# Rows of reciprocals behind the windowed attention, a new order in a recurrence, and output projections in rounded parts

## The chip, the cores and the metric

The kernel runs on one core of a Trainium2 chip. It computes two layers of a trunk for 512 latent tokens and 128 context tokens (1024 features, 640 tokens in five tiles of 128) from inputs in device memory. The metric is the device time of one execution in microseconds (us); lower is better. The engines are TensorE (PE, matrix products into PSUM; PEld loads its stationary operand), VectorE (DVE), ScalarE (ACT), GpSimd (POOL) and SyncE (SP, which issues the transfers). Each works through its own queue in order, and they wait for each other by semaphores.

## The reference

Layer 0 mixes by a gated linear recurrence beside a differential attention, layer 1 by a windowed attention with a sink logit. Each mixer ends in an output projection, a residual sum and a layer norm; then come routed experts. Cut to the three places of this change:

```python
def step(S, inp):                         # recurrence, chunks of 16 tokens, two directions, four heads
    ...
    o = einsum('bhcd,bhde->bhce', q_dec, S) + einsum('bhcs,bhse->bhce', scores, vc)
    S_new = exp(b_end)[..., None] * S + einsum('bhsd,bhse->bhde', kc * exp(b_end - b), vc)
...
p = softmax(concatenate([s_loc, s_ctx, sink], -1))          # windowed attention, 16 heads
out = einsum('..qk,..kd->..qd', p_loc, v) + einsum('..qk,..kd->..qd', p_ctx, v_ctx)
...
out = einsum('ble,ed->bld', mixed, w_out)                   # output projection of both layers
y = layer_norm(ALPHA * y + gate * out, ln_g, ln_b)
```

## The kernel before

The program is a row of phases, each a block with one hand-written queue per engine; a block ends when all its queues have ended. The order of the work is the order in which the functions are called in each queue. Three phases are touched.

**Recurrence** (`phase_hgrn`). Four heads, ten steps each: five token tiles, alternately of the forward and the backward direction. A step on TensorE: `products` makes the outer product of keys and values (L1056, into one of two banks) and then the products inside the tile (L1064, L1067); `before` of the next step makes its scores (L1040, L1042) and transposes its keys (L1046); in steps 4 to 9 `modulation` multiplies eight weight tiles of a vector for later (L234, two buffers, loaded by SP at L751); `states` reads the four states of the step for the output (L1079). On VectorE `update` masks the scores (L964) and makes the four new states one after the other (L974); before them it waits for the outer product and, through the semaphore `inter`, for the reads of the step before. Between the updates VectorE and ScalarE prepare the next head (VectorE L909 to L941, ScalarE L793 to L820). ScalarE's copy of the transposed keys (`turned`, L845), which the next outer product needs, stands in ScalarE's queue behind that work. At a head's start ScalarE copies the output of the head before out of PSUM (L824, L825) once its last states are read, squares it (L829), and goes on with sigmoids (L793). The four states of a tile and direction have eight slots, four per parity of the step.

**Windowed attention** (`phase_attention_odd`). Eight pairs of heads with five query tiles each, 40 steps. A latent tile looks at two tiles of context keys and up to three latent ones, so its scores are 512 or 640 wide; those of the context tile are 128 wide. TensorE per step: scores of the next step (L1576), value products of the step before (L1601), transposes of this step's probabilities (L1588). VectorE: sum and reciprocal of the row sums (L1666, L1667), scaling of both heads' probabilities (L1670), masked scores with their maxima for the next step (L1652, L1655), copy of the output of the step before (L1683), copy of the fifth transposed tile (L1677). ScalarE: exponentials of the next step (L1622, L1625), copies of this step's transposes (L1633).

**Output projection and norm** (`phase_residual_norm` with `which` 0, once per layer). The weights lie in four slots of 256 columns. TensorE goes through the four slots and, inside, the five token tiles, eight f32 products each (L1767). VectorE waits for the gate rows and the five residual tiles, which SP loads at the phase's start (L1724, L1734), then multiplies and adds each result (L1827, L1830); when all 20 are done it takes the statistics (L1797).

Of the kernel before, what the change touches and what calls it, by code (L numbers as in the profile page):

```python
# [641 lines left out]
def phase_hgrn(k, a):  # L642
# [89 lines left out]
    with nc.Block() as block:  # L732
# [169 lines left out]
        def _(dve):  # L902
# [55 lines left out]
            def update(h, s):  # L958
# [70 lines left out]
        def _(pe):  # L1029
# [17 lines left out]

            def products(h, s):

                g = STEPS * h + s  # L1050
                x, dn, n, t = step(h, s)
# [4 lines left out]
                nc.tensor.matmul(k.bank(6 + s % 2), khT[:, s % 2, :], vblk[:, s % 2].rearrange("p j n -> p (j n)"),  # L1056
                                 start=True, stop=True).then_inc(S["u"], 1)
                pe.wait_ge(S["and"], g + 1)
# [54 lines left out]
            mean_square(HEADS - 1, 0)  # L1113
            mean_square(HEADS - 1, 1)
# [389 lines left out]
def phase_attention_odd(k, a):  # L1504
# [9 lines left out]
    probT = k.at(12800, 2560).rearrange("p (b m n) -> p b m n", b=2, m=2)  # L1514
    sink, negsink = k.at(15360, 16), k.at(15376, 16)
    top, negm, rsum, esink, rinv = (k.at(15392 + 80 * j, 80) for j in range(5))
    N = CHUNKS * TILES
    S = {n: k.sem(f"ao_{n}") for n in ("v_in", "mask_in", "sink_in", "qk", "max", "small", "exp", "gap", "esink", "scaled",
                                       "turned", "copied_act", "copied_dve", "pv", "out", "sink_neg")}
# [26 lines left out]
    with nc.Block() as block:  # L1546
# [13 lines left out]
        def _(pe):  # L1560
# [30 lines left out]
            def pv(j):  # L1591
# [50 lines left out]
        def _(dve):  # L1642
            c = Chain(k, dve, "ao_dve")

            def maxima(j):
# [15 lines left out]

            def scale(j):
# [3 lines left out]
                c.link(nc.vector.tensor_tensor(r, rsum[:, 2 * j:2 * j + 2], esink[:, 2 * j:2 * j + 2], ALU.add))  # L1666
                c.link(nc.vector.reciprocal(r, r))  # L1667
# [32 lines left out]
def phase_residual_norm(k, a, l, which):  # L1700
# [4 lines left out]
    S = {n: k.sem(f"ln_{n}_{tag}") for n in ("rows_in", "affine_in", "done", "read", "stats", "lnvar", "rstd", "shift",  # L1705
                                             "normed", "scaled", "ready", "out", "mixed", "fold")}
    y_in = [k.sem(f"ln_y_in{t}_{tag}") for t in range(TILES)]
# [9 lines left out]
    last_norm = l == DEPTH - 1 and which == 1  # L1717
    next_mod, next_scale, next_shift = (k.mod[l], SC2, SH2) if which == 0 else (k.mod[1], SC1, SH1)
    with nc.Block() as block:
        @block.sync  # L1720
# [35 lines left out]
        def _(pe):  # L1756
            if which == 1:
                return
            for s in range(4):
                n = base + s  # L1760
                pe.wait_ge(k.w_landed[n % WSLOTS], 16 * (n // WSLOTS + 1))
                for t in range(TILES):
                    g = s * TILES + t
                    if g >= 8:
                        pe.wait_ge(S["read"], g - 7)
                    for c in range(KC):
                        last = nc.tensor.matmul(k.bank(g % 8)[:, 0:UNIT], k.mx[:, c, t * P:(t + 1) * P],  # L1767
                                                k.wst[n % WSLOTS][:, c, :], start=(c == 0), stop=(c == KC - 1))
                    last.then_inc(S["done"], 1)

        @block.scalar
        def _(act):
            for t in range(TILES):
                act.wait_ge(S["stats"], t + 1)
# [9 lines left out]
        def _(dve):  # L1784
# [23 lines left out]
            def affine(t):  # L1808
                if last_norm and t >= 0:
# [3 lines left out]
                    nc.vector.tensor_tensor(k.y[:, t, :], k.y[:, t, :], ln_b, ALU.add).then_inc(S["ready"], 1)  # L1813

            if not last_norm:
                fold()
            dve.wait_ge(S["rows_in"], 32)
            if which == 0:
                for t in range(TILES):
                    dve.wait_ge(y_in[t], 16)  # L1820
                for s in range(4):
                    for t in range(TILES):
                        g = s * TILES + t
                        cols = slice(s * UNIT, (s + 1) * UNIT)
                        dve.wait_ge(S["done"], g + 1)
                        x = tmp[:, g % 2, 0:UNIT]
                        nc.vector.tensor_tensor(x, k.bank(g % 8)[:, 0:UNIT], gate_rows[:, t // LAT_TILES, cols],  # L1827
                                                ALU.mult).then_inc(S["read"], 1)
# [590 lines left out]
```

## Time and profile before

| | us |
|---|---|
| median of 3 runs (2580.96 to 2584.09) | 2583.82 |
| the profiled execution | 2587.97 |
| its span, first to last instruction | 2586.2 |
| TensorE busy | 2097.0 (81%) |
| VectorE busy | 1607.6 (62%) |
| ScalarE busy | 1271.7 (49%) |

Times inside the trace count from the span's start. Busy shares are means over phases with different limits: the experts alone hold TensorE at nearly 100% in two long stretches, while the recurrence and the attentions leave every engine idle for a part of each step. So the phases are read one by one. An f32 matrix product shows as two records; one of the rounded type as one.

### The profile page before, as it was taken

To read this page: it belongs to the slowest core of one execution; us is meant where nothing else is said; L and a number is where in the kernel's file an instruction comes from. 1 tells how busy PE (TensorE), PEld (TensorE's weight loads), DVE (VectorE), ACT (ScalarE), POOL (GpSimd) and SP (SyncE) were. 2 spreads that over 40 slices of the span, in tenths; PEclk is the share of its full clock that TensorE was granted. 3 is DMA by queue.
4 is the path that set the end of the run, shared out by engine and by line. 5 is a ranking of instruction groups with operands and counts; after the bars stand their busy time and mean duration, and the time that the engine had idled before them with its cause. 6 is when DMAs were issued, how large, how long until landed. Compare 5 with 4: busy or idle time off the path is not lost. (4 is left out here: it accounts for less than half of the span.)

```text
span 2586.2 us, 30167 instructions
## 1 busy us (share of the span) xinstructions
PE 2097.0 (81%) x11080; PEld 1470.5 (57%) x11080; DVE 1607.6 (62%) x2127; ACT 1271.7 (49%) x1411; POOL 259.2 (10%) x262
## 2 busy tenths in 40 slices
PE   4999787856773499999999297678844999999990
PEld 2989755524563366666666154456733666666660
DVE  2222355537426588888888321776365888888884
ACT  2111243215412478777777400464124787777773
POOL 0000021110000022111120001000000121111200
PEclk7999888869895799999999699899957999999995
DMA  6553133331104799999998522001047999999984
GB/s 236 174 190 97 43 104 103 125 106 40 57 0 177 279 381 391 381 390 379 385 386 304 183 90 65 15 1 58 1 177 272 387 390 382 389 372 391 383 310 159
DMA packets 180727, 565.78 MB, mean 219 GB/s; under 512 B 19014, under 2 KB 56420, under 8 KB 177548
## 3 DMA queue, kind: packets, MB, share of 16 engines
q1 hardware_dynamic: 174476, 543.37, 56.1%
q0 software_dynamic: 6144, 20.98, 3.5%
q8 instruction: 68, 1.11, 0.2%
q14 instruction: 39, 0.32, 0.0%
HBM read 531.40 MB, written 32.92 MB: 218 GB/s over the span
## 5 line engine op out<-in xcount | busy, mean ns | idle before, releaser
L2252 DVE TENSOR_TENSOR low<-raw,high 128x2048 fp32r<-128x2048 f32 x288 | 654.2, 2285 | 61.3 <-ACT high L2178 61.2
L2178 ACT CAST high<-raw 128x2048 fp32r<-128x2048 f32 x288 | 551.1, 1915 | 162.5 <-PE psum L2129 152.2
L2127 PE MATMUL psum<-high,rows_split 128*80 128x512 f32 x1024 | 409.2, 400 | 13.0 <-DVE low L2252 13.0
L2128 PE MATMUL psum<-low,rows_split 128*80 128x512 f32 x1024 | 404.6, 395 | 0.0
L2129 PE MATMUL psum<-high,rows_split 128*80 128x512 f32 x1024 | 400.9, 392 | 0.0
L2252 DVE TENSOR_TENSOR low<-memory,high 128x2048 fp32r<-128x2048 f32 x96 | 219.5, 2286 | 20.0 <-ACT high L2178 20.0
L2178 ACT CAST high<-memory 128x2048 fp32r<-128x2048 f32 x96 | 183.1, 1907 | 70.0 <-PE psum L2129 66.9
L2127 PEld LDWEIGHTS psum<-high,rows_split 128*80 128x80 f32 x1024 | 152.2, 149 | 95.4 <-DVE low L2252 15.4
L2127 PE MATMUL psum<-high,hid_split 128*80 128x512 f32 x512 | 202.9, 396 | 0.0
L2129 PEld LDWEIGHTS psum<-high,rows_split 128*80 128x80 f32 x1024 | 152.5, 149 | 87.2 <-issue 1.4
L2128 PE MATMUL psum<-low,hid_split 128*80 128x512 f32 x512 | 201.7, 394 | 0.0
L2129 PE MATMUL psum<-high,hid_split 128*80 128x512 f32 x512 | 200.0, 391 | 0.0
L2128 PEld LDWEIGHTS psum<-low,rows_split 128*80 128x80 f32 x1024 | 152.5, 149 | 76.6 <-issue 1.1
L1767 PE MATMUL psum<-memory 128*128 128x256 f32 x640 | 140.2, 382 | 1.4 <-PEq L1328 0.7
L1767 PEld LDWEIGHTS psum<-memory 128*128 128x128 f32 x640 | 122.6, 192 | 18.7 <-issue 1.8
L2078 POOL TENSOR_TENSOR memory<-memory 128x1 f32<-128x1 f32 x32 | 51.4, 1608 | 751.0 <-ACT memory L2208 751.0
L1622 ACT ACTIVATE area<-area 128x512 f32<-128x512 f32 (+2 forms) x80 | 56.0, 701 | 115.9 <-DVE area L1655 115.6
L415 PE MATMUL psum<-memory,area 128*128 128x128 f32 x96 | 20.7, 354 | 100.0 <-PEq L160 50.2
L2129 PEld LDWEIGHTS psum<-high,hid_split 128*80 128x80 f32 x512 | 75.8, 148 | 42.6
L2127 PEld LDWEIGHTS psum<-high,hid_split 128*80 128x80 f32 x512 | 75.7, 148 | 40.4
L540 PE MATMUL psum<-h_high,in_high 128*128 128x320 f32 x384 | 90.4, 316 | 10.1 <-DVE in_low L596 10.1
L2128 PEld LDWEIGHTS psum<-low,hid_split 128*80 128x80 f32 x512 | 75.8, 148 | 38.9
(295 smaller groups left out, 3353.0 us busy)
## 6 DMA issues: line engine op xcount, KB each, us to landing
raw<-in_w_exp_gate SPq DMA_DIRECT2D x64, 2048.0 KB, 11.3
raw<-in_w_exp_down SPq DMA_DIRECT2D x48, 2048.0 KB, 11.9
raw<-in_w_exp_up SPq DMA_DIRECT2D x32, 2048.0 KB, 12.0
memory<-in_w_exp_up SPq DMA_DIRECT2D x32, 2048.0 KB, 12.2
memory<-in_w_exp_down SPq DMA_DIRECT2D x16, 2048.0 KB, 12.0
area<-in_w_mod SPq DMA_DIRECT2D x24, 1024.0 KB, 5.7
memory<-in_w_mod SPq DMA_DIRECT2D x32, 768.0 KB, 4.4
memory<-in_w_in_even SPq DMA_DIRECT2D x16, 1024.0 KB, 7.7
```

What stands on the lines that cost most here:

```text
L415: nc.tensor.transpose(k.bank(c % 2)[:, t * P:(t + 1) * P], k.y[:, t, c * P:(c + 1) * P], k.ident)
L540: last = nc.tensor.matmul(k.bank(2 * part + e % 2)[:, 0:HALF], w, x[:, c, part * HALF:(part + 1) * HALF], start=(c == 0 and w is wh and x ...
L1622: nc.scalar.activation(p, p, ACT.Exp, bias=negm[:, u:u + 1], accum_out=rsum[:, u:u + 1]).then_inc(S["exp"], 1)
L1767: last = nc.tensor.matmul(k.bank(g % 8)[:, 0:UNIT], k.mx[:, c, t * P:(t + 1) * P], k.wst[n % WSLOTS][:, c, :], start=(c == 0), stop=(c == ...
L2078: nc.gpsimd.tensor_tensor(v["tick"][:, 4 + q:5 + q], v["iota"][:, 0:1], v["iota"][:, 0:1], ALU.add)
L2127: nc.tensor.matmul(out, x, high[:, c, :], start=(h == 0 and c == 0), stop=False)
L2128: nc.tensor.matmul(out, x, low[:, c, :], start=False, stop=False)
L2129: last = nc.tensor.matmul(out, lo, high[:, c, :], start=False, stop=(h == 1 and c == 3))
L2178: nc.scalar.copy(dst, raw).then_inc(S["high"], 1)
L2252: nc.vector.tensor_tensor(out, raw, high, ALU.subtract).then_inc(S["low"], 1)
```

## The change

Three parts. In the recurrence, `products` is cut into `outer` and `inside`. The states of a step are read one step later, at the end of the next step; those of a head's last step are read between the next head's first outer product and its inside products. The updates wait for the reads of four steps before. In the windowed attention the probabilities stay unscaled: the transposes wait for the exponentials, VectorE takes the next step's maxima before this step's reciprocals, TensorE brings the reciprocals to rows (a product of the reciprocal column, repeated 64 times, with the identity, one for each head, into free columns of the output's bank), and VectorE copies those rows out and multiplies the output by them. In the output projections ScalarE rounds the attention output and the weights to a short type (the high parts), VectorE subtracts to get the low parts, and TensorE adds up three products, high by high, low by high and high by low, 512 columns wide.

```diff
@@ phase_hgrn, update @@
-                if g:
-                    dve.wait_ge(S["inter"], g)
+                if g >= 4:
+                    dve.wait_ge(S["inter"], g - 3)
@@ phase_hgrn, TensorE @@
-                    products(h, s)
+                    outer(h, s)
+                    if s == 0 and h:
+                        states(h - 1, STEPS - 1)
+                    inside(h, s)
...
-                    states(h, s)
+                    if s:
+                        states(h, s - 1)
...
+            states(HEADS - 1, STEPS - 1)
@@ phase_attention_odd, TensorE: turn, pv @@
-                    pe.wait_ge(S["scaled"], 2 * j + m + 1)
+                    pe.wait_ge(S["exp"], 2 * j + m + 1)
...
+                pe.wait_ge(S["inverse"], j + 1)
+                for m in range(2):
+                    nc.tensor.matmul(k.bank(6)[DH * m:DH * m + DH, P:2 * P],
+                                     rinv[:, 2 * j + m:2 * j + m + 1].broadcast_to([P, DH]), k.ident, start=True, stop=True)
@@ phase_attention_odd, VectorE @@
-                for m in range(2):
-                    p = prob[:, j % 2, m, 0:width(j)]
-                    nc.vector.tensor_scalar(p, p, rinv[:, 2 * j + m:2 * j + m + 1], None, ALU.mult).then_inc(S["scaled"], 1)
...
-                nc.vector.tensor_copy(k.mx[:, i, t * P:(t + 1) * P], k.bank(6)[:, 0:P]).then_inc(S["out"], 1)
+                nc.vector.tensor_copy(inverse_rows, k.bank(6)[:, P:2 * P]).then_inc(S["moved"], 1)
+                dve.wait_ge(S["moved"], j + 1)
+                nc.vector.tensor_tensor(k.mx[:, i, t * P:(t + 1) * P], k.bank(6)[:, 0:P], inverse_rows,
+                                        ALU.mult).then_inc(S["out"], 1)
...
-                scale(j)
                 if j + 1 < N:
                     maxima(j + 1)
+                inverse(j)
@@ phase_residual_norm, TensorE @@
+            for s in range(2):
                 for t in range(TILES):
...
                     for c in range(KC):
+                        pe.wait_ge(S["w_high"], PIECES * s + c // 2 + 1)
+                        nc.tensor.matmul(out, mix_high[:, c, tok], w_high[:, s, :, c, :], start=(c == 0), stop=False)
+                    pe.wait_ge(S["mix_low"], t + 1)
+                    for c in range(KC):
+                        nc.tensor.matmul(out, mix_low[:, c, tok], w_high[:, s, :, c, :], start=False, stop=False)
+                    for c in range(KC):
+                        pe.wait_ge(S["w_low"], PIECES * s + c // 2 + 1)
+                        last = nc.tensor.matmul(out, mix_high[:, c, tok], w_low[:, pair(s), :, c, :], start=False,
+                                                stop=(c == KC - 1))
@@ phase_residual_norm, ScalarE @@
+                round_mixed(0)
+                for piece in range(PIECES):
+                    round_weights(0, piece)
+                for t in range(1, TILES):
+                    round_mixed(t)
+                for piece in range(PIECES):
+                    round_weights(1, piece)
@@ phase_residual_norm, VectorE @@
+            if which == 0:
+                low_mixed(0)
+                for piece in range(PIECES):
+                    low_weights(0, piece)
             if not last_norm:
                 fold()
             dve.wait_ge(S["rows_in"], 32)
             if which == 0:
                 for t in range(TILES):
                     dve.wait_ge(y_in[t], 16)
-                for s in range(4):
+                for s in range(2):
                     for t in range(TILES):
...
+                        if s == 0 and t + 1 < TILES:
+                            low_mixed(t + 1)
+                            low_weights(1, t)
                         dve.wait_ge(S["done"], g + 1)
```

`round_mixed` and `round_weights` are one ScalarE copy of 1024 columns each (five tiles of the attention output, two halves of four weight pieces), `low_mixed` and `low_weights` one VectorE subtraction of the same size.

Where the order of instructions moves: TensorE's queue at the end of the first head of the recurrence, in the kernel before (L234 is the last modulation, L1079 the reads of the states, L1056 the outer product, L1064 the inside product).

```order
L234 MATMUL psum<-memory 2x384 x8
L1079 MATMUL psum<-area,memory 128x32 x4
L1056 MATMUL psum<-memory 128x512
L1064 MATMUL psum<-memory,area 128x128
L1067 MATMUL psum<-memory,area 128x4x16
```

The same place in the change (L1083 reads the states, L1055 is the outer product, L1068 the inside product).

```order
L234 MATMUL psum<-memory 2x384 x8
L1083 MATMUL psum<-area,memory 128x32 x4
L1055 MATMUL psum<-memory 128x512
L1083 MATMUL psum<-area,memory 128x32 x4
L1068 MATMUL psum<-memory,area 128x128
L1071 MATMUL psum<-memory,area 128x4x16
```

A second group of reads stands between the outer product and the inside product; the first group now belongs to the step before the last.

VectorE's queue in a wide step of the windowed attention before (L1666 sum, L1667 reciprocal, L1670 scaling, L1652 and L1655 maxima of the next step, L1683 output, L1677 fifth tile).

```order
L1666 TENSOR_TENSOR area<-area 128x2
L1667 RECIPROCAL area<-area 128x2
L1670 TENSOR_SCALAR area<-area 128x640 x2
L1652 ISA area<-psum,area 128x640
L1652 ISA area 128x1
L1655 SCALAR_TENSOR_TENSOR area<-area 128x1
L1652 ISA area<-psum,area 128x640
L1652 ISA area 128x1
L1655 SCALAR_TENSOR_TENSOR area<-area 128x1
L1659 TENSOR_TENSOR area<-area 128x2
L1683 COPY memory<-psum 128x128
L1677 COPY area<-psum 128x2x128
```

The same step in the change (L1664 and L1667 maxima, L1678 sum, L1680 reciprocal, L1693 rows of reciprocals, L1695 multiplied output).

```order
L1664 ISA area<-psum,area 128x640
L1664 ISA area 128x1
L1667 SCALAR_TENSOR_TENSOR area<-area 128x1
L1664 ISA area<-psum,area 128x640
L1664 ISA area 128x1
L1667 SCALAR_TENSOR_TENSOR area<-area 128x1
L1671 TENSOR_TENSOR area<-area 128x2
L1678 TENSOR_TENSOR area<-area 128x2
L1680 RECIPROCAL area<-area 128x2
L1693 COPY area<-psum 128x128
L1695 TENSOR_TENSOR memory<-psum,area 128x128
L1687 COPY area<-psum 128x2x128
```

The two scalings are gone, the maxima stand first, and the output takes a second instruction.

## Rows read from the trace of the kernel before

**Rows 1.** Windows: us, busy time and count per engine, granted clock, DMA share, GB/s.

```profile
250.00:300.00 50.00, 50.00 (x427) 50.00 (x426) 14.24 (x21) 4.35 (x3) 0.00 (x0) 1.00 0.07 22
309.00:545.00 236.00, 179.20 (x1032) 115.53 (x1032) 122.88 (x286) 86.31 (x148) 41.80 (x42) 0.81 0.36 114
950.00:1350.00 400.00, 398.55 (x1860) 259.80 (x1859) 344.60 (x209) 310.31 (x235) 76.12 (x72) 1.00 1.02 383
1626.00:1795.00 169.00, 128.48 (x1200) 93.57 (x1200) 128.59 (x497) 100.63 (x280) 0.00 (x0) 0.95 0.03 6
```

**Rows 2.** Timeline, output projections: start, length, instruction, idle before and its releaser.

```profile
691.73 70.88 PE L1767 MATMUL psum<-memory 128*128 128x256 f32 x320 [0.71 <-PEq L1328]
704.06 0.42 DVE L1827 TENSOR_TENSOR memory<-psum,area 128x256 f32<-128x256 f32 x1 [11.86 <-PE psum L1767]
...
1795.06 69.31 PE L1767 MATMUL psum<-memory 128*128 128x256 f32 x320 [0.66 <-PEq L1546]
1808.38 0.42 DVE L1827 TENSOR_TENSOR memory<-psum,area 128x256 f32<-128x256 f32 x1 [12.85 <-DMA area<-y_rows]
```

**Rows 3.** Costliest groups of the page: busy us, mean ns, idle before.

```profile
L2252 DVE TENSOR_TENSOR low<-raw,high 128x2048 fp32r<-128x2048 f32 x288 | 654.2, 2285 | 61.3 <-ACT high L2178 61.2
L2178 ACT CAST high<-raw 128x2048 fp32r<-128x2048 f32 x288 | 551.1, 1915 | 162.5 <-PE psum L2129 152.2 <-DMA raw<-in_w_exp_up 8.7 <-DMA raw<-in_w_exp_gate 1.3
```

**Rows 4.** Timeline of the windowed attention, two wide steps, and the next head pair.

```profile
1677.32 1.35 PE L1576 MATMUL psum<-area 64*128 64x384 f32 x8 [0.98 <-DVE area L1652]
1678.61 0.16 DVE L1666 TENSOR_TENSOR area<-area 128x2 f32<-128x2 f32 x1 [0.75 <-ACT area L1625]
1679.94 0.81 DVE L1652 CUSTOM_DVE_ANT_0 area<-psum,area 128x640 f32<-128x640 f32 x1
1680.54 1.31 PE L1588 MATMUL psum<-memory,area 128*128 128x128 f32 x10
1681.79 1.13 PE L1576 MATMUL psum<-area 64*128 64x256 f32 x8
1682.85 1.05 ACT L1633 COPY area<-psum 128x512 f32<-128x512 f32 x2
1683.95 1.31 PE L1601 MATMUL psum<-area 128*64 128x128 f32 x20 [1.03 <-ACT area L1633]
1685.20 1.31 PE L1588 MATMUL psum<-memory,area 128*128 128x128 f32 x10
...
1698.50 0.16 DVE L1666 TENSOR_TENSOR area<-area 128x2 f32<-128x2 f32 x1 [0.76 <-ACT area L1625]
```

**Rows 5.** VectorE's groups by line: busy us, mean ns, idle before.

```profile
L1670 DVE TENSOR_SCALAR area<-area 128x512 f32<-128x512 f32 (+2 forms) x80 | 34.2, 470 | 1.4
L1683 DVE COPY memory<-psum 128x128 f32<-128x128 f32 x40 | 11.4, 285 | 2.4 <-PE psum L1601 2.4
```

**Rows 6.** Line 974, the updates: idle before it, and who waited for it (us, times).

```profile
  PE psum L1056: 90.2, 40
...
  PE psum L1079: 7.6, 13
```

**Rows 7.** Timeline of the recurrence: a chain in step 7, then a head's end.

```profile
412.61 1.10 PE L1056 MATMUL psum<-memory 128*128 128x512 f32 x2
416.21 0.46 ACT L820 COPY area<-area 128x320 f32<-128x320 f32 x1 [4.58 <-DVE area L933]
416.88 1.13 PE L1056 MATMUL psum<-memory 128*128 128x512 f32 x2 [0.45 <-ACT memory L845]
...
428.25 1.08 PE L1079 MATMUL psum<-memory 128*128 128x32 f32 x8
429.16 1.10 PE L1056 MATMUL psum<-memory 128*128 128x512 f32 x2
432.84 0.25 ACT L845 COPY memory<-psum 128x128 f32<-128x128 f32 x1
433.14 1.13 PE L1056 MATMUL psum<-memory 128*128 128x512 f32 x2 [0.20 <-ACT memory L845]
```

More of the change, by code:

```diff
@@ L1046, in before, with outer @@
                 nc.tensor.transpose(k.bank(4)[:, 0:P], x.kh[:, tile], k.ident).then_inc(S["kt"], 1)
-            def products(h, s):
+            def outer(h, s):
                 g = STEPS * h + s
-                x, dn, n, t = step(h, s)
                 pe.wait_ge(S["kht"], g + 1)
@@ L1057, in products, with inside @@
                                  start=True, stop=True).then_inc(S["u"], 1)
+            def inside(h, s):
+                g = STEPS * h + s
+                x, dn, n, t = step(h, s)
                 pe.wait_ge(S["and"], g + 1)
@@ L1515, in phase_attention_odd @@
     sink, negsink = k.at(15360, 16), k.at(15376, 16)
+    inverse_rows = k.at(15800, P)
     top, negm, rsum, esink, rinv = (k.at(15392 + 80 * j, 80) for j in range(5))
     N = CHUNKS * TILES
-    S = {n: k.sem(f"ao_{n}") for n in ("v_in", "mask_in", "sink_in", "qk", "max", "small", "exp", "gap", "esink", "scaled",
+    S = {n: k.sem(f"ao_{n}") for n in ("v_in", "mask_in", "sink_in", "qk", "max", "small", "exp", "gap", "esink", "summed", "inverse", "moved",
                                        "turned", "copied_act", "copied_dve", "pv", "out", "sink_neg")}
@@ L1665, in scale @@
                 dve.wait_ge(S["esink"], j + 1)
-                c.link(nc.vector.tensor_tensor(r, rsum[:, 2 * j:2 * j + 2], esink[:, 2 * j:2 * j + 2], ALU.add))
-                c.link(nc.vector.reciprocal(r, r))
-                for m in range(2):
-                    p = prob[:, j % 2, m, 0:width(j)]
-                    nc.vector.tensor_scalar(p, p, rinv[:, 2 * j + m:2 * j + m + 1], None, ALU.mult).then_inc(S["scaled"], 1)
+                nc.vector.tensor_tensor(r, rsum[:, 2 * j:2 * j + 2], esink[:, 2 * j:2 * j + 2], ALU.add).then_inc(S["summed"], 1)
+                dve.wait_ge(S["summed"], j + 1)
+                nc.vector.reciprocal(r, r).then_inc(S["inverse"], 1)
             def copy(j):
@@ L1705, in phase_residual_norm @@
     S = {n: k.sem(f"ln_{n}_{tag}") for n in ("rows_in", "affine_in", "done", "read", "stats", "lnvar", "rstd", "shift",
-                                             "normed", "scaled", "ready", "out", "mixed", "fold")}
+                                             "normed", "ready", "out", "mix_high", "mix_low", "w_high", "w_low")}
     y_in = [k.sem(f"ln_y_in{t}_{tag}") for t in range(TILES)]
@@ L1718, in phase_residual_norm, with pair @@
     next_mod, next_scale, next_shift = (k.mod[l], SC2, SH2) if which == 0 else (k.mod[1], SC1, SH1)
+    PIECES = KC // 2
+    def pair(s):
+        return (base + 2 * s) % WSLOTS // 2
+    if which == 0:
+        views = "p (s u c n) -> p s u c n"
+        raw = k.at(k.WST, 8192).rearrange(views, s=2, u=2, c=KC)
+        mix_high, mix_low = (k.rounded(f"{n}_{tag}", at, 5120).rearrange("p (c n) -> p c n", c=KC)
+                             for n, at in (("mix_high", 0), ("mix_low", k.MX)))
+        w_high, w_low = (k.rounded(f"{n}_{tag}", at, 8192).rearrange(views, s=2, u=2, c=KC)
+                         for n, at in (("out_high", 8192), ("out_low", k.WST)))
     with nc.Block() as block:
@@ L1765, in _ @@
                         pe.wait_ge(S["read"], g - 7)
+                    pe.wait_ge(S["mix_high"], t + 1)
+                    tok, out = slice(t * P, (t + 1) * P), k.bank(g % 8)
                     for c in range(KC):
-                        last = nc.tensor.matmul(k.bank(g % 8)[:, 0:UNIT], k.mx[:, c, t * P:(t + 1) * P],
-                                                k.wst[n % WSLOTS][:, c, :], start=(c == 0), stop=(c == KC - 1))
+                        pe.wait_ge(S["w_high"], PIECES * s + c // 2 + 1)
[7 more added lines that the diff above has]
+                                                stop=(c == KC - 1))
                     last.then_inc(S["done"], 1)
@@ L1772, in _, with round_mixed, round_weights @@
         def _(act):
+            def round_mixed(t):
+                tok = slice(t * P, (t + 1) * P)
+                nc.scalar.copy(mix_high[:, :, tok], k.mx[:, :, tok]).then_inc(S["mix_high"], 1)
+            def round_weights(s, piece):
+                for n in (base + 2 * s, base + 2 * s + 1):
+                    act.wait_ge(k.w_landed[n % WSLOTS], 16 * (n // WSLOTS + 1))
+                cs = slice(2 * piece, 2 * piece + 2)
+                nc.scalar.copy(w_high[:, s, :, cs, :], raw[:, pair(s), :, cs, :]).then_inc(S["w_high"], 1)
+            if which == 0:
+                round_mixed(0)
[5 more added lines that the diff above has]
+                    round_weights(1, piece)
             for t in range(TILES):
@@ L1813, in affine, with low_mixed, low_weights @@
                     nc.vector.tensor_tensor(k.y[:, t, :], k.y[:, t, :], ln_b, ALU.add).then_inc(S["ready"], 1)
+            def low_mixed(t):
+                tok = slice(t * P, (t + 1) * P)
+                dve.wait_ge(S["mix_high"], t + 1)
+                nc.vector.tensor_tensor(mix_low[:, :, tok], k.mx[:, :, tok], mix_high[:, :, tok],
+                                        ALU.subtract).then_inc(S["mix_low"], 1)
+            def low_weights(s, piece):
+                cs = slice(2 * piece, 2 * piece + 2)
+                dve.wait_ge(S["w_high"], PIECES * s + piece + 1)
+                nc.vector.tensor_tensor(w_low[:, pair(s), :, cs, :], raw[:, pair(s), :, cs, :], w_high[:, s, :, cs, :],
+                                        ALU.subtract).then_inc(S["w_low"], 1)
+            if which == 0:
+                low_mixed(0)
+                for piece in range(PIECES):
+                    low_weights(0, piece)
             if not last_norm:
@@ L1820, in _ @@
                     dve.wait_ge(y_in[t], 16)
-                for s in range(4):
+                for s in range(2):
                     for t in range(TILES):
                         g = s * TILES + t
-                        cols = slice(s * UNIT, (s + 1) * UNIT)
+                        cols = slice(s * NS, (s + 1) * NS)
+                        if s == 0 and t + 1 < TILES:
+                            low_mixed(t + 1)
+                            low_weights(1, t)
                         dve.wait_ge(S["done"], g + 1)
-                        x = tmp[:, g % 2, 0:UNIT]
-                        nc.vector.tensor_tensor(x, k.bank(g % 8)[:, 0:UNIT], gate_rows[:, t // LAT_TILES, cols],
+                        x = tmp[:, g % 2, 0:NS]
+                        nc.vector.tensor_tensor(x, k.bank(g % 8), gate_rows[:, t // LAT_TILES, cols],
                                                 ALU.mult).then_inc(S["read"], 1)
```

5 lines of the change are left out of this document (1 added, 4 removed).

## The prediction

> **What bounds the kernel now.** I read three stages, first each stage's window, then what each engine waits for inside it. In the recurrence (309 to 545 us) TensorE is busy for 179.2 us, VectorE for 122.9 and ScalarE for 86.3 at a granted clock of 0.81 [rows 1]: nobody is full, so waits set the time. In the windowed attention (1626 to 1795 us) TensorE and VectorE are both busy for 128 to 129 of 169 us [rows 1]: a loop through several engines. In the two output projections one line of TensorE runs without a gap, 70.88 and 69.31 us [rows 2]: there TensorE itself is the bound.
>
> **Output projections.** Now 160 products of 256 columns take 320 records, two per product, in 69.31 us: 0.433 us a product, 3.47 us for a token tile and a quarter of the output [rows 2]. The changed stage has 2 halves x 5 tiles x 24 rounded products of 512 columns. Their price: the expert stage issues 1860 matmuls, nearly all of 512 columns and of this rounded type, in 400 us, 0.215 us each [rows 1]; rounded products of 256 columns with the same 128 stationary columns come every 50/427 = 0.117 us [rows 1], twice that is 0.234. I take 0.22, nearer the row of the same width: 24 x 0.22 = 5.3 us per tile and half, 53 us a stage. That would save 16 to 18 us each if TensorE never waited.
>
> It waits at the start. ScalarE's 2048-column rounding takes 1.915 us and VectorE's subtraction 2.285 [rows 3]; the new pieces have 1024 columns, so some 1.0 and 1.2. Tile 0 needs one rounding of the attention output and four of the weights: the last is there at about 4.8 us, its eight products end near 5.3, the two other groups of eight follow with 1.75 each: 8.8 us. Tile 1's first group runs to 10.6. Its second needs VectorE's subtraction for tile 1, and that stands in VectorE's queue **behind the wait for all five residual tiles**, as no subtraction did before. VectorE passes this wait at 1808.38, 13.3 us after TensorE's start, in layer 1; in layer 0 at 704.06, 12.3 us after [rows 2] (the row names TensorE there, but its first group had long been done, so it was a transfer). With 1.2 us more, tile 1 goes on at 14.6 and 13.5 and ends at 18.1 and 17.0. From then on VectorE needs some 3.8 us a tile (two subtractions, two passes of 512 columns), less than 5.3, and ScalarE's 13 roundings are over by 13 us, so the other eight tiles run through: 42.4 us. TensorE ends at 60.5 and 59.4 instead of 69.3 and 70.9: 8.8 and 11.5 us, less 0.5 each for the last, wider VectorE passes, less 1 each for a slow clock after the stall. Sum **-17.5 us**, bounds -12 (0.234 a product and 3 us of slow clock each) and -22 (0.215, no slow clock).
>
> **Attention of layer 1.** Five steps (one query tile each) make a head pair and take 1698.50 - 1678.61 = 19.89 us, eight pairs 159 us [rows 4]. Today's loop runs through VectorE in every step: sum, reciprocal and scaling (1678.61 to 1679.94, 1.33 us), maxima and exponentials until ScalarE is free for its copies (to 1682.85, 2.91), 0.2 to the next sum: 4.44 for a wide step. The change takes the scaling (80 instructions, 34.2 us [rows 5]) out and lets the transposes wait for the exponentials alone; maxima stand before the reciprocal. What is late next is a loop over **two** steps: scores of a step (1.35 and 0.05 to VectorE), maxima and exponentials (2.91), ScalarE's copies of the step before, which queue behind these exponentials, until the value products start (1682.85 to 1683.95, 1.10), the new row products ahead of them (about 0.21: two of 128 columns in two passes, side by side like the value products of the same size, 20 records in 1.31), value products until the transposes start (1.25), transposes until the scores of the step after next (1680.54 to 1681.79, 1.25) [rows 4]: 8.12 for two wide steps, 4.06 each. With the three other widths scaled, two head pairs sum to 34.1, so 17.1 each; but behind the narrow context tile TensorE cannot follow the short loop. Its own work is 3.8 us for a wide step (1.1, 1.46, 1.25) and 1.3 for the narrow one, and if each step starts at the later of the loop and that, the pair takes 17.8. Saved: 8 x 2.1 = **-17 us**. VectorE hides the rest: its 128.6 us lose 34.2 and gain 40 multiplications of about 0.3, the price of today's copy out of the same bank (0.285 [rows 5]); the value products wait for that multiplication, but it ends about 0.9 us before the copies they wait for too. Without that cover it would cost 0.3 a step, 12 us. Bounds: -10 (0.2 more of handover per step: 18.6 a pair) and -24 (the loop alone, without the row products).
>
> **Recurrence.** The wait taken from the state updates never came last: before all 40 groups of updates VectorE stood until the outer product was done (90.2 us) [rows 6]. Moving the reads of the states one step back can spare only TensorE's own waits for the updates, 7.6 us in 13 places [rows 6]. In steps 4 to 9 of a head TensorE waits for something else: outer product (412.61), update, VectorE's next pass, ScalarE's copy (416.21) ahead of the transposed keys' copy, next outer product (416.88, after a wait for ScalarE) [rows 7]. That chain of 4.27 us holds no read of states and stays; in the last steps the modulation weights land late. So the gain is what stands in steps 1 to 3, about 6 us. Against it, at a head's end two groups of state reads now follow the modulation, with the outer product between them. Before, the last reads start at 428.25, the outer product at 429.16, and ScalarE's output copies, square, table load and sigmoid, all behind these reads, let the second outer product go at 433.14 [rows 7]. Now the last reads start one group and one outer product later, 0.91 + 0.95 = 1.9 us, and ScalarE's queue with them: twice 1.9, once 1.2 (the last head has no sigmoid) and 0.9 at the very end, 5.9 us. The first-state transfers, which wait for early reads, move by one step and are wanted eight steps later; modulation transfers and stores wait for other things. Sum **0**, bounds -6 (the ends of heads cost nothing) and +8 (nothing gained, and slow clock in the new gaps).
>
> Together -34.5. The profiled execution took 2587.97 us (span 2586.2 and 1.8 around it), the median is 4.15 lower: 2587.97 - 34.5 = 2553.5, and 2549.3 as a median.
>
> **A rule that speaks against the change.** The recurrence, where TensorE is busy for 76% of the window, was granted 0.81; the expert stage without gaps 1.00 [rows 1]: gaps cost clock. The Trainium skill says the same in TensorE: Matmul & The Clock Gate, section Loop structure matters more than you think: "Whether your matmuls stay warm is determined by **your loop nest**". By that rule a projection that never waited becomes one that begins with waits. If the clock came back at once, the two stages would give -19.5 us, and if it stayed at half for the other 18 groups, 5.3 us more each, +76; my 1 us each is near the first, since no wait is left after tile 1.
>
> **Rivals.** (A) The new order pays in the recurrence as it seems to: each of 40 steps loses the state reads, 0.91 us, -36 more: 2513. For it: TensorE is idle for 57 us there. Against it: the chains above. 5%. (B) The attention's handovers eat the gain, the row products waiting for both copies and reciprocals: -17 becomes 0, 2566. 10%. (C) The attention reaches TensorE's own pace, 15.2 us a pair, -37 in place of -17: 2529. For it: exponentials run earlier; against it: ScalarE's copies still queue behind them. 8%. (D) The split projection doesn't do what it says: weights and residual tiles hold tile 1 and later ones, 0 in place of -17.5: 2567. 5%; with B, 2584, no change: 2%. (E) Slower: the clock of the projections falls to 1.2 GHz in the opening wait and stays there. A group of 24 then costs 5.3 us more; with the two waiting tiles spared, 18 of 20 give 2549 + 95 = 2644. It decides from the seventh group on (34.5/5.3), and by the eighth the kernel is measurably slower. Against it: the present stage of layer 0 starts slow as well and still ends in 70.88 [rows 2]. 3%.
>
> **How the numbers follow.** 67% for the forecast, whose own range is 2537 to 2562 (the three terms' bounds do not fall together). I leave out A, C and E, 16%, and their near ends: 2534 to 2567. About 0.2%, some 5 us, is what a measurement of this kernel can tell from no change; faster by more: the forecast, A, B, C and D, 95%; within: B and D together, 2%; slower: E, 3%.
>
> **What would show it.** In the profile after: head pairs of the attention 17 to 18.5 us apart, TensorE waiting for ScalarE's copies before the value products; a first projection group of about 9 us, one wait of 3 to 4 us of TensorE for VectorE in the second, whose releaser waits for the residual transfer, then 5.2 to 5.6 us a group, and stages of 58 to 63 us; outer products that still wait for ScalarE, a recurrence within 6 us of its 236, and two groups of state reads around an outer product at each head's start. Wrong would be: a recurrence shorter by over 10 us, attention pairs under 16.5, or a granted clock of 0.5 inside a projection after its second tile.

## The result and the profile after

The changed kernel takes 2566.26 us (median of 5 runs, 2554.49 to 2573.27), the kernel before 2583.82 beside it. The ratio is 0.9931 (95% interval 0.9909 to 0.9952): 17.6 us faster, half of the 34.5 forecast. Its fastest run had a mean granted clock of 0.898, its slowest one of 0.887. The profiled execution took 2571.07 us, its span is 2569.3. Measured from the first to the last instruction of each phase, the two profiles differ in four places:

| phase | before, us | after, us | difference | forecast |
|---|---|---|---|---|
| recurrence | 235.0 | 249.0 | +14.0 | 0 |
| projection and norm, layer 0 | 95.0 | 86.6 | -8.4 | -10.0 |
| windowed attention | 168.7 | 153.6 | -15.1 | -17 |
| projection and norm, layer 1 | 93.7 | 86.5 | -7.2 | -7.3 |

So two parts gave about what they should, and the recurrence, forecast at nothing, took back 14 us.

**Recurrence.** Windows of the changed kernel (us, busy time and count of PE, PEld, DVE, ACT, POOL, granted clock, DMA share, GB/s): the whole phase, then heads two and three from first outer product to first outer product, head four up to its tenth, then a stretch inside head three.

```profile
308.60:557.60 249.00, 190.51 (x1032) 125.25 (x1032) 123.15 (x286) 86.51 (x148) 42.00 (x42) 0.75 0.34 108
...
375.81:424.55 48.74, 38.65 (x260) 25.80 (x260) 30.36 (x69) 18.72 (x35) 10.41 (x10) 0.96 0.42 136
424.55:487.48 62.93, 53.47 (x260) 34.75 (x260) 30.36 (x69) 18.95 (x35) 10.41 (x10) 0.69 0.36 113
487.48:539.79 52.31, 47.54 (x224) 31.77 (x225) 17.92 (x48) 7.95 (x17) 8.33 (x8) 0.66 0.26 81
...
444.70:472.10 27.40, 26.47 (x103) 16.30 (x103) 14.70 (x31) 6.43 (x14) 4.16 (x4) 0.50 0.29 87
```

Heads two and three run the same 260 matrix records. At 0.96 a head takes 48.74 us, at 0.69 it takes 62.93, and inside the latter stands a stretch of 27 us at the lower level, 1.2 GHz. The phase as a whole fell from 0.81 [rows 1] to 0.75. The kernel before, at 0.90, took 50.44 us for its third head:

```profile
429.16:479.60 50.44, 41.71 (x261) 26.88 (x260) 30.26 (x69) 18.82 (x35) 10.39 (x10) 0.90 0.41 130
```

The timeline of TensorE's queue in the changed kernel (start, length, instruction, idle before and releaser): a step at full clock, a head's start, a step at half clock.

```profile
408.99 1.13 PE L1055 MATMUL psum<-memory 128*128 128x512 f32 x2 [0.38 <-ACT memory L845]
411.76 1.08 PE L1083 MATMUL psum<-area,memory 128*128 128x32 f32 x8
413.28 1.12 PE L1055 MATMUL psum<-memory 128*128 128x512 f32 x2 [0.45 <-ACT memory L845]
...
424.55 1.10 PE L1055 MATMUL psum<-memory 128*128 128x512 f32 x2
425.50 0.97 PE L1083 MATMUL psum<-memory 128*128 128x32 f32 x8
427.40 0.46 PE L1068 MATMUL psum<-memory,area 128*128 128x128 f32 x2 [0.93 <-ACT area L825]
...
430.28 1.31 PE L1055 MATMUL psum<-memory 128*128 128x512 f32 x2 [1.69 <-ACT memory L845]
...
452.57 2.05 PE L1055 MATMUL psum<-memory 128*128 128x512 f32 x2
457.76 1.92 PE L1083 MATMUL psum<-area,memory 128*128 128x32 f32 x8
459.49 2.05 PE L1055 MATMUL psum<-memory 128*128 128x512 f32 x2
```

At full clock the step takes 4.29 us and its outer product waits for ScalarE, as before [rows 7]. At half clock it takes 6.92 us without one wait: now TensorE's own work is the bound. VectorE's wait ahead of the updates still ends with the outer product, as in [rows 6]:

```profile
  PE psum L1055: 96.2, 39
```

**Attention.** Timeline of TensorE from one head pair to the next (L1598 transposes, L1609 row products), and the group of the row products by line (busy us, mean ns, idle before):

```profile
1680.65 1.31 PE L1598 MATMUL psum<-memory,area 128*128 128x128 f32 x10
...
1684.42 1.31 PE L1598 MATMUL psum<-memory,area 128*128 128x128 f32 x10
...
1686.73 0.44 PE L1609 MATMUL psum<-memory,area 128*64 128x128 f32 x4 [0.57 <-ACT area L1647]
...
1697.37 0.44 PE L1609 MATMUL psum<-memory,area 128*64 128x128 f32 x4 [0.85 <-ACT area L1647]
...
1698.61 1.31 PE L1598 MATMUL psum<-memory,area 128*128 128x128 f32 x10
```

```profile
L1609 PE MATMUL psum<-memory,area 128*64 128x128 f32 x160 | 17.5, 297 | 12.7 <-ACT area L1647 11.9
```

The pair takes 17.96 us for the 19.89 of [rows 4], and what TensorE waits for is ScalarE's copies.

**Projections.** Timeline, layer 0 up to the first group without a wait, then layer 1's two waits:

```profile
707.17 3.96 PE L1794 MATMUL psum<-out_high,mix_high 128*128 128x512 f32 x8 [2.82 <-ACT out_high L1814]
714.67 1.99 PE L1794 MATMUL psum<-out_high,mix_high 128*128 128x512 f32 x8
717.56 1.23 DVE L1869 TENSOR_TENSOR mix_low<-memory,mix_high 128x1024 fp32r<-128x1024 f32 x1 [5.29 <-DMA area<-in_x_prompt]
718.84 2.13 PE L1797 MATMUL psum<-out_high,mix_low 128*128 128x512 f32 x8 [2.17 <-DVE mix_low L1869]
722.67 2.00 PE L1794 MATMUL psum<-out_high,mix_high 128*128 128x512 f32 x8
728.20 2.00 PE L1794 MATMUL psum<-out_high,mix_high 128*128 128x512 f32 x8
...
1785.78 3.96 PE L1794 MATMUL psum<-out_high,mix_high 128*128 128x512 f32 x8 [3.08 <-ACT out_high L1814]
...
1797.29 2.12 PE L1797 MATMUL psum<-out_high,mix_low 128*128 128x512 f32 x8 [1.98 <-DVE mix_low L1869]
```

The first eight products run at half rate (3.96 us for 2.0). The second tile waits for VectorE, and VectorE for the residual transfer. From 722.67 on a group takes 5.53 us, 0.230 a product, where [rows 2] had 0.433 for half the columns.

### The profile page after: what moved, and what is told of

Same layout as the page of the kernel before. It is cut to its first block and busy times, and to the rows that moved or that the text cites. A ratio compares the mean times of both kernels' runs of the same rounds, so it can differ in the third digit from the quotient of the medians.

```text
span 2569.3 us, 30188 instructions
## 1 busy us (share of the span) xinstructions
PE 2092.2 (81%) x11080; PEld 1458.6 (57%) x11080; DVE 1609.6 (63%) x2073; ACT 1297.5 (51%) x1437; POOL 259.2 (10%) x262
## 5 line engine op out<-in xcount | busy, mean ns | idle before, releaser
L616 DVE COPY area<-psum 128x320 f32<-128x320 f32 x24 | 11.8, 492 | 130.8 <-PE psum L540 130.8
L586 ACT COPY area<-psum 128x320 f32<-128x320 f32 x24 | 10.2, 426 | 160.6 <-PE psum L540 160.6
## 6 DMA issues: line engine op xcount, KB each, us to landing
raw<-in_w_exp_up SPq DMA_DIRECT2D x32, 2048.0 KB, 11.9
```

Of the source, the lines that this page charges most:

```text
L586: nc.scalar.copy(proj[:, e, 0:HALF], k.bank(e % 2)[:, 0:HALF]).then_inc(a_out, 1)
L616: nc.vector.tensor_copy(proj[:, e, HALF:NT], k.bank(2 + e % 2)[:, 0:HALF]).then_inc(b_out, 1)
```

## The experiments

The first theory: the new order of the recurrence loses time, and it loses it through the clock. Its rivals: the clock falls by chance in any order, or the loss is in waits.

### Each part by itself

`rec_back` puts the old recurrence into the changed kernel; the other three put one part of the change into the kernel before. The first two differ by this edit, in opposite directions:

```diff
-                    outer(h, s)
-                    if s == 0 and h:
-                        states(h - 1, STEPS - 1)
-                    inside(h, s)
...
-                    if s:
-                        states(h, s - 1)
+                    products(h, s)
...
+                    states(h, s)
```

> The changed kernel with the recurrence in its old order; attention and projections as changed. In the profile of the changed kernel everything up to the first output projection starts 13.3 us later than before, the rest saves 30 us. Theory 1: the new order loses time, by a TensorE clock that is granted lower in heads three and four (27.3 and 20.5 us stretches at 0.5). Undone: some 13 us less than the changed kernel, about 2553, and times that lie close together as before. Rival: the clock of the recurrence falls by chance in any order, and one profile caught a bad one: 2566 within 5 us, with times as far apart as the changed kernel's (2554 to 2573).

> The kernel before with the new order of the recurrence alone. Theory 1: slower than before by 5 to 15 us, about 2594, with times some 15 us apart, since the loss comes and goes with the clock; in its profile heads whose modulation runs at full clock are as short as before or shorter (48 to 49 us), heads at half clock 55 to 63. Rival (my sum of the prediction): 2584 within 5 us.

> The kernel before with the changed attention of layer 1 alone. The attention took 16.1 us less between its first and last TensorE instruction in the profile of the changed kernel. Theory 1: 16 us less than before, about 2568. Rival: part of it comes from elsewhere in the changed kernel or is given back behind it: 2571 or more, under 13 us gained.

> The kernel before with the split output projections alone. In the profile of the changed kernel the phase of layer 0 took 8.3 us less (86.9 for 95.2). Theory 1: layer 1 gains some 6 to 7, together 15 us, about 2569. Rival: the clock after the opening waits costs more in other runs: a gain under 10 us, 2574 or more.

| kernel | median, us (range) | ratio to before, 95% interval |
|---|---|---|
| `rec_back` | 2559.7 (2555.49 to 2560.57) | 0.9896 (0.9875 to 0.9916) |
| `rec_alone` | 2595.31 (2585.43 to 2614.77) | 1.0042 (1.0018 to 1.0066) |
| `att_alone` | 2572.24 (2569.2 to 2575.05) | 0.9950 (0.9934 to 0.9966) |
| `proj_alone` | 2566.52 (2562.17 to 2573.99) | 0.9930 (0.9910 to 0.9950) |

With the kernel before at 2585.68 here, the recurrence alone costs 10.9 us, the attention gains 12.9 and the projections 18.1 (each ratio's distance from 1 times that median). The product of the three ratios is 0.9922; the whole change has 0.9931. `rec_back` gained less over the changed kernel (0.9896 for 0.9931, some 9 us, the intervals just overlapping) than the 13 of its theory. Its 4 times lie 5 us apart, the 12 of `rec_alone` 29 and the 17 of the kernel before 18. In the 12 runs of `rec_alone` the time goes with the mean granted clock of the run: 2585.43 at 0.899, 2594.47 at 0.895, 2614.77 at 0.884. The kernel before takes 2584.68 to 2586.55 at 0.899, and at no clock from 0.896 to 0.899, where both have runs, do their medians lie more than 5 us apart. So at the same clock the new order costs little or nothing. Windows of `rec_alone`, the phase and its second head, the one that meets the low clock this time:

```profile
309.30:551.80 242.50, 187.63 (x1032) 123.75 (x1032) 123.12 (x286) 86.34 (x148) 41.92 (x42) 0.76 0.35 111
...
373.90:436.90 63.00, 56.14 (x261) 36.31 (x260) 30.36 (x69) 18.93 (x35) 10.39 (x10) 0.65 0.33 105
```

The other heads of this profile take 45.9, 50.9 and 45.1 us (the last to its tenth outer product), less than or about those of the old order. So one or two heads of four lose up to 12 us, not each head a little, and they aren't always the same ones. The old order isn't free of such stretches: the kernel before has one of 20 us in its fourth head, and the last 50 us of `rec_back`, which hold one from 496.0 to 529.5, had a mean of 0.66:

```profile
497.00:517.40 20.40, 19.47 (x75) 11.84 (x76) 6.86 (x17) 1.67 (x5) 3.11 (x3) 0.50 0.25 77
```

```profile
480.00:530.00 50.00, 45.12 (x209) 29.25 (x207) 17.17 (x47) 6.45 (x14) 7.68 (x8) 0.66 0.23 75
```

In the second and third head no profile of the old order has a stretch at half clock of over 7 us; the changed kernel has one of 27 there and `rec_alone` one of 34. So the clock falls in either order; in the profiles of the new one it falls in earlier heads. In `att_alone` the attention's phase is 15.7 us shorter (153.0 for 168.7) and nothing behind it gives that back (the projection and norm take 93.4 for 93.7), but the gain is the 12.9 us of the ratio, as the rival's number had it; the expected 16 lies within the interval (9 to 17 us).

### The recurrence: which of its edits, and is it the clock

`rec_end`, from the changed kernel:

```diff
                     outer(h, s)
-                    if s == 0 and h:
-                        states(h - 1, STEPS - 1)
                     inside(h, s)
...
                     if s:
                         states(h, s - 1)
+                    if s == STEPS - 1:
+                        states(h, s)
```

> The changed kernel, but the reads of a head's last states stand at that head's end again, ahead of the next head's first outer product; all other reads stay one step late. In the profiles so far the first two steps of a head take 5.73 and 3.7 to 7.1 us in the new order, 3.98 and 4.57 in the old, and long stretches at half clock follow in one or two heads of four in the new order only. Theory 1 (the sparse start of a head tips the clock): no stretch at half clock of over 14 us in the second and third head, those heads 48 to 50 us, about 2553. Rival (the late reads in the other steps tip it): long stretches as in the changed kernel, one or two heads of 60 us or more, 2566 within 7.

2553.59 us (2541.37 to 2566.54), ratio 0.9877 (0.9846 to 0.9908). The median is the theory's, but the spread is not: three runs took 2541.37 to 2548.27 at a mean clock of 0.898 to 0.902, three 2558.92 to 2566.54 at 0.890 or 0.891. In the profile, one of the latter, head two takes 60.4 us, 31 of them in one stretch at half clock.

```profile
377.00:437.40 60.40, 54.51 (x260) 35.60 (x260) 30.25 (x69) 18.81 (x35) 10.39 (x10) 0.67 0.34 112
...
395.00:426.00 31.00, 31.00 (x131) 18.73 (x130) 17.43 (x37) 5.53 (x13) 4.67 (x5) 0.51 0.33 103
```

So the sparse start of a head is not what makes the long stretches, or not alone. It does cost what the prediction put on it: the step from first to second outer product takes 4.2 us again, for 5.73.

`rec_fill`, from the changed kernel, ahead of every outer product:

```diff
+                if g >= 2:
+                    pe.wait_ge(S["upd"], g - 1)
+                nc.tensor.matmul(k.bank(6 + s % 2)[:, 0:256], k.ident, va[:, 0, 0:2, :].rearrange("p a n -> p (a n)"),
+                                 start=True, stop=True)
                 pe.wait_ge(S["kht"], g + 1)
```

> The changed kernel with one more product ahead of each outer product of the recurrence (identity by 256 columns, 0.43 us at full clock), whose result the outer product overwrites: work for TensorE where it waits for ScalarE. Theory 1 (the loss is the clock's): the long stretches at half clock go, heads 47 to 52 us, at most the 2566 of the changed kernel in spite of 17 us more work, most likely 2555 to 2560. Rival (waits, not the clock, make the loss, or the clock does not follow such work): slower than the changed kernel by 5 to 15 us, long stretches as before.

2550.32 us (2549.28 to 2558.84), ratio 0.9880 (0.9860 to 0.9901): 40 products more, and some 13 us (0.5% of 2583) less than the changed kernel, whose interval begins at 0.9909. Its phase takes 229.5 us at 0.87 and no stretch at half clock inside heads two to four is longer than 11 us; the one of 10 us stands in head two, which takes 54.3. The phase and the third head, then two steps of TensorE (L1053 is the extra product):

```profile
309.40:538.90 229.50, 182.31 (x1112) 120.55 (x1112) 123.08 (x286) 86.34 (x148) 41.85 (x42) 0.87 0.36 117
...
430.70:481.50 50.80, 43.53 (x280) 28.98 (x279) 30.36 (x69) 18.81 (x35) 10.39 (x10) 0.96 0.40 137
```

```profile
459.65 0.68 PE L1053 MATMUL psum<-area,memory 128*128 128x256 f32 x2
461.09 1.13 PE L1059 MATMUL psum<-memory 128*128 128x512 f32 x2 [0.77 <-ACT memory L845]
...
464.77 0.68 PE L1053 MATMUL psum<-area,memory 128*128 128x256 f32 x2
465.32 1.12 PE L1059 MATMUL psum<-memory 128*128 128x512 f32 x2
```

The extra product lies in the wait for ScalarE or adds up to 0.5 us to a step. At the same clock of 0.96 a head takes 50.80 us with it and 48.74 in the changed kernel without it. More work on an engine made the kernel faster although a head at full clock got no shorter: what came back was the clock's loss.

`rec_wait`, the old recurrence of `rec_back` with the relaxed wait alone:

```diff
-                if g:
-                    dve.wait_ge(S["inter"], g)
+                if g >= 4:
+                    dve.wait_ge(S["inter"], g - 3)
```

> The old recurrence with changed attention and projections (2559.7), and the updates wait for the reads of four steps before instead of one: the relaxed wait alone. The prediction: that wait never came last, so no change, 2560 within 3 us, and VectorE still stands before all 40 groups of updates until the outer product is done. Rival: it held the updates in steps where the records name another wait: 5 us or more gained.

2559.2 us (2552.79 to 2562.76), ratio 0.9900 (0.9880 to 0.9921): `rec_back` again, as the prediction had it. VectorE's wait ahead of the updates still ends with the outer product:

```profile
  PE psum L1056: 82.4, 39
```

### The projections' one wait

`back_early`, from `rec_back`: VectorE's queue.

```diff
                 for piece in range(PIECES):
                     low_weights(0, piece)
+                for t in range(1, TILES):
+                    low_mixed(t)
             if not last_norm:
                 fold()
...
-                            low_mixed(t + 1)
                             low_weights(1, t)
```

> The old recurrence with changed attention and projections (2559.7), and VectorE's four subtractions of the attention output's later tiles moved ahead of its wait for the residual tiles. Theory 1: TensorE's one wait in each projection (2.2 and 2.0 us, and the slow clock of the group around it) goes, 2 to 4 us each: about 2554. Rival: VectorE then comes later to something else (the weights' low parts of the second half, the reading of banks), or the clock falls all the same: 2560 within 2.

2545.4 us (2543.58 to 2548.41), ratio 0.9849 (0.9829 to 0.9870). The wait is gone from both layers; in layer 0 (L1785 high by high, L1788 low by high, L1791 high by low):

```profile
691.79 2.00 PE L1788 MATMUL psum<-out_high,mix_low 128*128 128x512 f32 x8
693.62 2.02 PE L1791 MATMUL psum<-out_low,mix_high 128*128 128x512 f32 x8
695.48 2.00 PE L1785 MATMUL psum<-out_high,mix_high 128*128 128x512 f32 x8
697.32 2.00 PE L1788 MATMUL psum<-out_high,mix_low 128*128 128x512 f32 x8
```

The two phases take 84.1 and 84.7 us for 86.6 each in `rec_back`: 4.4 us in all, the lower end of what was expected. By the ratios the kernel gained 12 us, more than its theory said, and the profiles put the rest in the recurrence: the same code took 226.7 us at 0.85 for 237.7 at 0.79. So the old order has a spread of its own, and two kernels that differ in another place can differ there. What the wait costs varies too. In `rec_wait`, which still has it, the clock fell to half behind it in layer 0 (0.50 from 704.1 to 707.5), and that phase took 89.8 us:

```profile
702.80 2.71 PE L1788 MATMUL psum<-out_high,mix_low 128*128 128x512 f32 x8 [3.32 <-DVE mix_low L1860]
705.31 3.03 PE L1791 MATMUL psum<-out_low,mix_high 128*128 128x512 f32 x8
```

### Together

All four have the early subtractions. The first three read states late but a head's last states at its end, with the extra product in all steps, in steps 0 to 3 (`if s < 4`) or in 4 to 9 (`if s >= 4`); the last has the old recurrence with the extra product in all steps. The edits are those shown; the recurrence is measured from its first to its last instruction.

> Late reads of states, but those of a head's last step at its end; the subtractions ahead of the residual wait; and the extra product of 256 columns ahead of every outer product. Reads at the head's end alone left times between 2541 and 2567, the early subtractions take 4.4 us off the two phases. Theory 1 (the extra products hold the clock also here): no stretch at half clock over 14 us in the second and third head, times within 10 us, about 2541. Rival: the long stretches come back in some runs, 2537 to 2562.

> The same, with the extra product in the steps 0 to 3 of a head alone, that is, up to where the clock first dips (the start of the modulation). Theory 1a (what TensorE did before the dip decides whether it lasts): as good as with all, about 2541, no long stretches. Theory 1b (what it does inside the dip decides): long stretches in one head or more, times up to 2560.

> The same, with the extra product in the steps 4 to 9 of a head alone. Theory 1b (what TensorE does inside the dip decides): no stretch at half clock over 14 us in the second and third head, and the 0.4 us more in the first steps saved: about 2538, the fastest. Theory 1a: long stretches come back, times up to 2560.

> The old recurrence, early subtractions (2545.4 without the extra products) and the extra product ahead of every outer product. Theory 1: the old order has no long stretches to lose, so the extra products cost what they take on the path: 2545 to 2551. Rival: they also shorten the dips of 7 us that the old order has in each head: 2540 or less.

| kernel | median, us (range) | ratio to before, 95% interval | recurrence, us at clock |
|---|---|---|---|
| `end_early_fill` | 2542.27 (2536.16 to 2547.47) | 0.9834 (0.9812 to 0.9855) | 227.7 at 0.84 |
| `end_early_fill03` | 2547.65 (2546.38 to 2552.52) | 0.9864 (0.9843 to 0.9886) | 228.5 at 0.83 |
| `end_early_fill49` | 2545.44 (2540.13 to 2563.15) | 0.9868 (0.9838 to 0.9898) | 219.7 at 0.86 |
| `back_early_fill` | 2548.16 (2545.44 to 2550.72) | 0.9861 (0.9840 to 0.9883) | 233.4 at 0.87 |

`end_early_fill` has the lowest ratio, 24 us under the changed kernel; all four intervals lie under that of the changed kernel. In the old order the extra products bring nothing (2548.16 beside the 2545.4 of `back_early`), as its first theory said, though not for its reason: two profiles of that order have long stretches, in the fourth head. The interval of `end_early_fill` overlaps that of `back_early` (0.9829 to 0.9870), so it is not shown that the new order with extra products beats the old one without them. Where they have to stand is not settled: with steps 0 to 3 the times lie 6 us apart and the profile has no long stretch in the heads, with steps 4 to 9 one run of five took 2563.15 at a mean clock of 0.889, as low as in the changed kernel, while the profiled one had the shortest recurrence of all. That one run, which has no trace, leans to the first steps (theory 1a). The two profiles lean the other way: the longest stretch at half clock in the second and third head is 7 us with steps 0 to 3 and 3 us with steps 4 to 9.

## Why the prediction was right, and where it was wrong

**Output projections, -17.5: right in the sum, the parts a little off.** The forecast's own terms add up to -17.3. The phases gained 15.6 us in the profile, the part alone 18.1. The first tile ended 9.6 us after the phase's start (705.04 to 714.67; forecast 8.8). The wait of the second was there, for the reason given, with 2.2 and 2.0 us in place of 3 to 4. A product cost 0.230 us, near the bound of 0.234 and not the 0.22 taken. TensorE ended 62 us after the phases' starts, where 59.4 and 60.5 were forecast. The slow clock was put behind the wait of the second tile, at 1 us each. In the changed kernel it stood in the first eight products instead (3.96 us for 2.0), and the products behind that wait ran at nearly full pace (2.13 and 2.12 for 2.00). Only `rec_wait` shows it where it was put. Rival E did not happen, nor D.

**Attention, -17: right in the sum, not in each step.** A pair takes 17.96 us for the forecast 17.8, eight pairs save 15.4, and the phase gained 15.1. The wait that was named is there: TensorE waits for ScalarE's copies (11.9 us), and VectorE's new multiplication holds nobody. But two wide steps in a row start 3.77 us apart (1680.65 to 1684.42), TensorE's own 3.8 and not the 4.06 of the loop, and the step into the next pair takes 4.62 (1693.99 to 1698.61). That the pair came out within 0.2 us is in part luck. Rivals B and C, no gain or 15.2 a pair, are out.

**Recurrence, 0 (-6 to +8): the step that failed.** The sum of waits was about right as long as the clock is full. Where both run at full clock (the second head after, the third before), the second outer product of a head came 1.75 us later (5.73 for 3.98, forecast 1.9), each of the next three steps took 0.9 less (3.67, 2.62 and 5.74 for 4.57, 3.53 and 6.64), the chain of 4.27 stayed at 4.29, and the relaxed wait was worth nothing (`rec_wait`). Mis-sized was the term of slow clock in this stage, which stood only inside the bound of +8: the whole stage measured +14.0 us in the profile and +10.9 (4.7 to 17.1) with the part alone. I had weighed the rule on gaps and the clock against the projections and not against the recurrence, whose TensorE is idle for 57 of 236 us and was at 0.81 already. `rec_fill` shows that the clock is the cause, and the runs of `rec_alone` that the time goes with it. Which of the new order's edits lets it stay low is open: `rec_end` takes the gap at the head's start away and long stretches remain, and `rec_wait`, with the relaxed wait alone, has none of over 7 us in heads two to four. That leaves the late reads in the other steps, by themselves or with the relaxed wait; no run has them by themselves.

**The whole.** -34.5 was forecast, -17.6 came. The direction holds, but that the time lies inside the range is luck. 2566.26 lies beyond the forecast's own 2537 to 2562, and beyond what the bound of the recurrence alone allows (2549.3 + 8 = 2557). The stated range reaches to 2567, less than 1 us further, only for the sake of rivals B (2566) and D (2567), and neither of them happened.

## What to carry to other kernels

In a stage whose waits share the time with TensorE's work, cost a new order twice, once at each level of the clock: here a step goes from 4.29 to 6.92 us, and the bound from a chain through ScalarE to TensorE itself. If such a stage gets slower and its waits did not grow, compare the granted clock per head or per step first, in several runs and profiles, as one can catch either level. A few harmless products in the waits then test whether the loss is the clock's; here they won it back in the new order and gained nothing in the old. And before a subtraction is queued behind a wait for transfers, ask who waits for it: moving it ahead of that wait took both stalls away.

## What the hardware showed that was not expected

TensorE can look busy and stay at 1.2 GHz: 26.47 of 27.40 us in the changed kernel and 31.00 of 31.00 in `rec_end` stand beside a granted clock of 0.50 and 0.51. The Trainium skill, TensorE: Matmul & The Clock Gate, section What's actually happening, says that activity releases the throttle. The records of these two stretches show an engine with next to no gaps that was not released, so a busy row of the profile alone does not tell which level comes next. And the same code meets different clocks: the recurrence in its old order took between 226.7 us at 0.85 and 237.7 at 0.79 in five profiles, in the new one 242.5 at 0.76 and 249.0 at 0.75 in two.
